# A hybrid decoder step: the recurrent end states computed at the end of the attention loop, and taken in by ScalarE and GpSimd

### What does this kernel compute?

```python
def step(S, inp):                       # one chunk of the recurrence
    qc, kc, vc, gc = inp
    cum = jnp.cumsum(gc, axis=2)
    ...
    last = cum[:, :, -1:, :]
    S_new = jnp.exp(last[:, :, 0, :])[..., None] * S \
            + jnp.einsum('bhsd,bhse->bhde', kc * jnp.exp(last - cum), vc)
    return S_new, o
...
oc = _rmsnorm(oc, hgrn_g) * jax.nn.silu(gc)
o = jnp.concatenate([oa, of, oc], axis=-1) @ w_out     # output projection
x = x + o
x = x + 0.5 * _swiglu(_rmsnorm(x, norm_ffn2_g[l]), ffn2_w_gate[l], ffn2_w_up[l], ffn2_w_down[l])
```

### What was edited?

The products of the prompt's end state move from block 26 to behind the last block's scores, and those of the samples' states from block 27 to behind the last turned outputs, ahead of the output projection. VectorE still decays the samples' states in block 27 (`decay_states`). ScalarE copies the samples' products out of PSUM during the output projection, one after each of its first three pairs of output tiles, and GpSimd adds them to the states. SyncE issues the weights of the output projection first, then waits for the states, stores them, and goes on with the second feed-forward. The spread values of the new tokens move to other columns of `P`.

```diff
 def ring_units():
-            if i == END0 + 2:
-                order += [(L, "prompt_state")]
-            if i == END0 + 3:
-                order += [(L, "states", j) for j in range(3)]
...
-        order += [(L, "weights", q, u) for u in range(3)] + [(L, "values", q), (L, "out", q)]
+        order += [(L, "prompt_state")] + [(L, "weights", q, u) for u in range(3)] + [(L, "values", q), (L, "out", q)]
+        order += [(L, "states", j) for j in range(3)]
...
+        state_sums = P[:, 0:3 * 512].rearrange("p (j b e) -> p j b e", j=3, b=DB)
-        spread_values = [x[0:NS, 0:512] for x in (b[0], P[:, T["qc"] * NT:], P[:, T["fc"] * NT:], b[3], b[2])]
+        spread_values = [P[0:NS, at:at + 512] for at in ((T["kf"] + 2) * NT, T["qc"] * NT, T["qc"] * NT + 512, T["qc"] * NT + 1024, (T["ic"] + 2) * NT)]
...
 SyncE
+                sp.wait_ge(keys_turned, (L + 1) * BLOCKS * 3)
+                for m in range(4):
+                    wout_chunks(L, m)
                 sp.wait_ge(prompt_state_copied, L + 1)
-                sp.wait_ge(sample_states_done, L + 1)
+                sp.wait_ge(sample_states_done, L * 3 + 3)
                 for j, (hs, p0) in enumerate(((0, 0), (2, 0), (4, 64))):
                     ...
-                sp.wait_ge(keys_turned, (L + 1) * BLOCKS * 3)
-                for m in range(4):
-                    wout_chunks(L, m)
                 with sp.Fori(0, GU) as i:
                     gu_chunk(1, L, i)
...
 GpSimd, behind its last value page
+                pool.wait_ge(states_decayed, L + 1)
+                for j in range(3):
+                    r = slice(0, 128) if j < 2 else slice(64, 128)
+                    pool.wait_ge(*was_read(L, "states", j))
+                    if j:
+                        pool.wait_ge(sample_states_done, L * 3 + j)
+                    pool.tensor_tensor(states[r, j, :, :], states[r, j, :, :], state_sums[r, j, :, :], ALU.add).then_inc(sample_states_done, 1)
...
 ScalarE, in the output projection
+                def copy_state_sums(j):
+                    r = slice(0, 128) if j < 2 else slice(64, 128)
+                    bank = ring_bank(L, "states", j)
+                    act.wait_ge(state_products_ready, L * 3 + j + 1)
+                    act.activation(state_sums[r, j, :, :], PS[r, bank, :].rearrange("p (b e) -> p b e", b=DB), ACT.Copy).then_inc(read_act[bank], 1)
...
                     for k in (2 * p, 2 * p + 1):
                         split_x(L * 3 + 2, xh, k)
+                    if p < 3:
+                        copy_state_sums(p)
                 ffn(1, L, xh if L + 1 < DEPTH else None)
...
 VectorE
-                def sample_states():
-                    for j in range(3):
-                        ...
-                        dve.tensor_tensor(states[r, j, :, :], states[r, j, :, :], PS[r, bank, :].rearrange("p (b e) -> p b e", b=DB), ALU.add).then_inc(read_dve[bank], 1)
...
                     if i == END0 + 3:
-                        copy_prompt_state()
-                    if i == END0 + 4:
-                        sample_states()
+                        decay_states()
...
                 gates(q)
+                copy_prompt_state()
                 prompt_out_lo()
...
 TensorE
                         rec_state_sums()
-                        prompt_states()
-                    if i == END0 + 3:
-                        state_products()
...
+                prompt_states()
                 turn_weights(DB - 1)
                 values(DB - 1)
                 turn_outputs(DB - 1)
+                state_products()
...
+                for j in range(3):
+                    te.wait_ge(*was_read(L, "states", j))
                 ffn(1, L)
```

More of the change, by code:

```diff
@@ L207, with reader @@
 ring_bank = lambda *name: UNIT[name] % RING
-def read_by_act(name):
-    return name[1] == "squares" or name[1] == "keys" and name[3] != 1 or name[1] == "weights" and name[3] == 0
+def reader(name):
+    by_act = name[1] in ("squares", "states") or name[1] == "keys" and name[3] != 1 or name[1] == "weights" and name[3] == 0
+    return "act" if by_act else "dve"
 def ring_reads():
@@ L216, in ring_reads @@
     for name in ring_units():
-        bank, act = ring_bank(*name), read_by_act(name)
-        done[bank, act] = done.get((bank, act), 0) + 1
-        reads[name] = done[bank, act]
+        bank, engine = ring_bank(*name), reader(name)
+        done[bank, engine] = done.get((bank, engine), 0) + 1
+        reads[name] = done[bank, engine]
         previous[name] = last.get(bank)
@@ L391, in trunk @@
             sem(n) for n in ("end_keys_ready", "end_keys_turned", "end_keys_copied", "rec_out_ready", "rec_squares_ready", "rec_mean_squares_ready", "rec_rstd_ready", "rec_out_done", "mixed_ready"))
-        spread_values_ready, sample_states_done, states_in = (sem(n) for n in ("spread_values_ready", "sample_states_done", "states_in"))
+        spread_values_ready, states_decayed, states_in = (sem(n) for n in ("spread_values_ready", "states_decayed", "states_in"))
+        sample_states_done = sem("sample_states_done")
         prompt_state_ready, prompt_state_copied, state_products_ready = (sem(n) for n in ("prompt_state_ready", "prompt_state_copied", "state_products_ready"))
@@ L397, in trunk @@
         read_dve = [sem(f"read_dve{j}") for j in range(RING)]
-        was_read = lambda *name: ((read_act if read_by_act(name) else read_dve)[ring_bank(*name)], READS[name])
+        was_read = lambda *name: ((read_act if reader(name) == "act" else read_dve)[ring_bank(*name)], READS[name])
         pads_cleared, decode_queries_ready, sample_sums_taken = (sem(n) for n in ("pads_cleared", "decode_queries_ready", "sample_sums_taken"))
@@ L1521, in copy_prompt_state, with decay_states @@
                     give(prompt_state_copied)
+                def decay_states():
                     dve.wait_ge(rec_out_ready, L + 1)
@@ L1527, in copy_prompt_state @@
                     ch.catch_up()
-                def sample_states():
-                    for j in range(3):
-                        r = slice(0, 128) if j < 2 else slice(64, 128)
-                        bank = ring_bank(L, "states", j)
-                        dve.wait_ge(state_products_ready, L * 3 + j + 1)
-                        dve.tensor_tensor(states[r, j, :, :], states[r, j, :, :], PS[r, bank, :].rearrange("p (b e) -> p b e", b=DB), ALU.add).then_inc(read_dve[bank], 1)
-                    for j in range(3):
-                        dve.wait_ge(*was_read(L, "states", j))
-                    give(sample_states_done)
+                    give(states_decayed)
                 def rec_outputs():
```

### Where does the old version spend its time?

How to read it: one execution, slowest core, us unless ns; L and a number is a source line. 1 busy time by engine, 2 the same in 40 slices (tenths; PEclk the granted TensorE clock), 3 DMA queues, 4 the chain that set the end, 5 groups by cost and what they waited for, 6 DMA issues and landing times. The chain is left out here.

```text
span 1720.1 us, 35333 instructions
## 1 busy us (share of the span) xinstructions
PE 1608.1 (93%) x13333; PEld 1492.0 (87%) x13333; DVE 1059.7 (62%) x1800; ACT 666.5 (39%) x969; POOL 160.6 (9%) x329
## 2 busy tenths in 40 slices
PE   6999999979989689999999999999799887999998
PEld 6999999966666489999999999999567666999997
DVE  6666557646576476665566665666556755766654
ACT  4333332436453443333343333425554442433323
POOL 0000000022424200000000000000233431000000
PEclk9999999989999799999999999999898997999999
DMA  6544455556757444444444444554766773544444
GB/s 199 155 154 153 136 152 131 147 188 206 236 180 242 146 147 147 146 147 139 154 156 153 153 141 143 157 143 121 226 211 206 218 216 120 170 153 150 140 141 141
DMA packets 282107, 282.34 MB, mean 164 GB/s; under 512 B 42894, under 2 KB 270918, under 8 KB 281862
## 3 DMA queue, kind: packets, MB, share of 16 engines
q1 hardware_dynamic: 266210, 234.28, 44.8%
q0 software_dynamic: 14464, 46.48, 8.5%
q10 hardware_dynamic: 1316, 0.03, 0.1%
HBM read 274.34 MB, written 6.40 MB: 163 GB/s over the span
## 5 line engine op out<-in xcount | busy, mean ns | idle before, releaser
L1647 PE MATMUL PS<-xh,whi 128*128 128x320 f32 x1840 | 576.0, 313 | 12.7 <-DVE xl L965 7.0
L1647 PE MATMUL PS<-xl,whi 128*128 128x320 f32 x1840 | 569.2, 309 | 0.0
L1647 PE MATMUL PS<-xh,wlo 128*128 128x320 f32 x1840 | 569.2, 309 | 0.0
L644 ACT ACTIVATE whi<-raw 128x2048 fp32r<-128x2048 f32 (+2 forms) x181 | 331.1, 1829 | 571.5 <-PE PS L1647 566.9
L956 DVE TENSOR_TENSOR wlo<-raw,whi 128x2048 fp32r<-128x2048 f32 (+2 forms) x181 | 395.3, 2184 | 235.2 <-ACT whi L644 233.0
L1647 PEld LDWEIGHTS PS<-xh,whi 128*128 128x128 f32 x1840 | 346.1, 188 | 15.9 <-DVE wlo L956 10.1
L1647 PEld LDWEIGHTS PS<-xh,wlo 128*128 128x128 f32 x1840 | 346.1, 188 | 1.5
L1647 PEld LDWEIGHTS PS<-xl,whi 128*128 128x128 f32 x1840 | 345.9, 188 | 0.0
L1647 PE MATMUL PS<-hh,whi 128*128 128x320 f32 x704 | 217.7, 309 | 0.0
L1647 PE MATMUL PS<-hl,whi 128*128 128x320 f32 x704 | 217.5, 309 | 0.0
L1647 PE MATMUL PS<-hh,wlo 128*128 128x320 f32 x704 | 217.5, 309 | 0.0
(11 more groups left out here) (262 smaller groups left out, 1793.6 us busy)
## 6 DMA issues: line engine op xcount, KB each, us to landing
raw<-in_ffn_w_gate SPq DMA_DIRECT2D x45, 1024.0 KB
raw<-in_ffn_w_up SPq DMA_DIRECT2D x45, 1024.0 KB
raw<-in_ffn_w_down SPq DMA_DIRECT2D x32, 1024.0 KB
key_pages<-in_cache_moba_k SPq DMA_DIRECT2D x128, 192.0 KB, 2.8
value_pages<-in_cache_moba_v POOLq DMA_DIRECT2D x128, 192.0 KB, 3.2
raw<-in_w_in SPq DMA_DIRECT2D x46, 512.0 KB
key_pages<-in_cache_fox_k SPq DMA_DIRECT2D x128, 160.0 KB, 3.5
value_pages<-in_cache_fox_v POOLq DMA_DIRECT2D x128, 160.0 KB, 3.8
```

Of the source, the lines that this page charges most:

```text
L644: act.activation(whi[s][:, 0:nk, 0:w], raw[s][:, 0:nk, 0:w], ACT.Copy).then_inc(hi_done[s], 1)
L1647: last = te.matmul(out, w[wslot][r, kt, cols], x[r, at, :], start=start and n == 0 and m == 0, stop=stop and n == len(ktiles) - 1 and m == 2)
```

### How fast was the old version?

| | before |
|---|---|
| median of 3 runs | 1723.29 us (1721.86 to 1725.35) |
| profiled execution: its time, its span | 1721.82 us, 1720.1 us |
| busy: TensorE, VectorE, ScalarE, GpSimd | 1608.1, 1059.7, 666.5, 160.6 us |
| mean granted clock of TensorE | 0.966 |
| granted clock at 570 to 640 us: 560:580, 580:590, 590:600, 600:610, 610:620 | 0.93, 0.67, 0.50, 0.95, 1.00 |

### What did the forecast say?

At the end of attention TensorE's stream sets the time up to sequence 6's values, then the last value pages. Terms -4.6 + 0.5 + 8.6 + 1.5 + 2.0 = +8.0 us a layer, +16 us for two: 1739 us, range 1728 to 1750.

### Faster or slower?

The edit cost 1.0% of the run time.

| | before | after |
|---|---|---|
| median | 1722.57 us (1721.53 to 1725.35, 4 runs) | 1740.62 us (1739.64 to 1744.09, 4 runs) |
| ratio | | 1.0101 (95%: 1.0084 to 1.0119) |
| profiled execution: time, span | 1721.82, 1720.1 us | 1739.8, 1738.1 us |
| busy: TensorE, VectorE, ScalarE, GpSimd | 1608.1, 1059.7, 666.5, 160.6 us | 1617.9, 1062.2, 669.3, 167.3 us |
| mean granted clock of TensorE | 0.966 | 0.959 |

The kernel is about 18 us slower. The timeline of SyncE's queue after the change, first layer, answers the earlier trace rows: all six state stores now stand ahead of the gate load.

What follows compares the result with a forecast made beforehand.

Steps and rivals of the forecast that it cites:

- largest term: Before the second feed-forward: gate load issued at about 630.5 instead of 621.94, behind third state and six stores; +8.6 us a layer.
- TensorE loses the prompt's and the samples' state products: End of each layer's attention: products of 0.97 and 3.7 us leave, with VectorE's additions and copies; about 4.6 us earlier.
- The samples' products overrun the wait at the tail: Before the output projection: about 6 us at clock 0.50 against a 3.60 us wait, full clock sooner; +0.5 us.
- The stores ahead in the queue: At the first gate load of the second feed-forward: small packets of the stores ahead add perhaps 1.5 us a layer.
- A long idle halves the clock: Around the delayed gate load: an idle of over 10 us should halve TensorE's clock again, +2 us a layer.

### Why was the prediction right?

The forecast was 1739 us and the kernel took 1740.62. Its largest term held: the first gate weights of the second feed-forward are asked for only after the last sample state has been copied, added and stored, and ScalarE already waited for that load. The trace shows the load issued at 631.71 instead of 621.94 us, and ScalarE's wait for it at 10.21 instead of 2.40 us. This is the main cause: with the changed kernel's gate load alone moved ahead of the state wait, the time came back to 0.9993 of the kernel before, from 1.0101. The forecast gave this term 8.6 us a layer. Counted from the last split of output weights, the load went out 8.9 us later in both layers, and its weights were split 8.6 and 9.0 us later.

The other terms, point by point:

- *TensorE loses the prompt's and the samples' state products while it is the pacing engine, which gives back 4.6 us a layer.* Mis-sized: 2.8 and 3.8 us came back. The 3.7 us that the samples' products filled were not all work on the path. The third of them had itself waited 0.75 us, until 553.46, for VectorE's copy of older outputs, which ended at 553.3. After the change that copy ends at 553.1, and the turning of keys that stands in their place waits 1.74 us for it. TensorE ran toward nearly the same release, so of the 3.7 us 2.0 came back in the first layer and 1.4 in the second. With VectorE's copy done earlier, ahead of the small operations for the gates of a new sequence, 3.6 and 4.2 us came back at this place. The same wait stood at five more places in each layer, in the kernel before too; without it (8.6 us in the first layer of the changed kernel, 0.3 with the early copy) the kernel with the gate load moved became 13.6 us faster.
- *The samples' products overrun the wait at the tail, but the clock returns earlier: +0.5 us.* Near: +0.4 and -0.7 us. They took 5.38 us where about 6 were estimated, and from 600 to 604 us the granted clock was 1.00, against 0.86 before.
- *The stores ahead in the queue delay the gate load by 1.5 us more.* It didn't happen: from issue to split it took 5.64 us (631.71 to 637.35), against 6.00 before. The cost of the stores is the time of their issue: in the kernel before with only the stores moved behind the output weights, the first gate weights were split 3.6 us later in each layer, and the kernel took 1.0032 times its time.
- *A long idle halves the clock, +2 us.* The clock did fall to 0.50 (636 to 644 us). Up to the next gate split the two layers lost only 0.7 us each; part of the low stretch lies in the idle itself, which is already counted.
- *Not foreseen.* GpSimd's additions of 1.5 to 1.6 us run beside VectorE's additions in the output projection, which then take 1.45 instead of 0.49 us. TensorE's wait behind them grew from 1.01 to 1.95 us, and its clock then fell for a while, to a mean of 0.63 from 612 to 616 us. Between the second and the last split of output weights each layer lost 2.5 us, about 1.0 by the wait and the rest by the clock. With one column added instead of 512, the kernel with the gate load moved was 3.8 us faster.

So the sum per layer was -4.6 + 0.5 + 8.6 + 1.5 + 2.0 = +8.0 us in the forecast, and -3.3 - 0.1 + 8.8 + 0.7 + 2.5 = +8.6 us on the chip, as means of the two layers, each term rounded (the 8.8 has the queue in it). Another 0.4 us a layer came ahead of the place of the change. Errors of size, the gain too large and the queue and the clock too dear, were made up for by the contention that was missing. That the total was closer than its parts is luck.

### What carries over to other kernels?

In an engine that issues transfers in order, a wait put ahead of a load delays that load, whatever it is for: look at the first load behind each wait that is moved, and at whether anyone already waits for it. An engine that never idles for long may still be held by another one. Before counting removed work as gained, see which release the next instruction waits for and when that came: of 3.7 us taken off TensorE here, 1.4 to 2.0 us came back. One execution can differ from another by several us before the change acts, so what a stage gained is counted from an event just ahead of it. Work handed to GpSimd to relieve VectorE is not free while VectorE runs additions of its own on the path.

### What did the runs show of the hardware?

An addition of 128x320 on VectorE took 0.49 us alone and 1.45 to 1.47 us when a GpSimd addition of 128x512 or 64x512 (1.50 to 1.64 us) was under way. It ended about 0.35 us after GpSimd's, in all three places of the first layer. In the kernel after, second place:

```profile
617.00 1.64 POOL L638 TENSOR_TENSOR states<-states,P 128x512 f32<-128x512 f32 x1 [7.53 <-ACT P L898]
617.01 0.48 DVE L986 TENSOR_TENSOR tmp<-X 128x320 f32<-128x320 f32 x1
617.53 1.47 DVE L987 TENSOR_TENSOR sqsum<-sqsum,tmp 128x320 f32<-128x320 f32 x1
```

The Trainium skill, page "SBUF — State Buffer", section "Who interferes with whom", says that a VectorE instruction with two inputs in SBUF contends with a GpSimd instruction that reads SBUF. The same page of the Trainium skill, section "Summary: rules for kernel authors", says that of the two the later one to issue is blocked until the first finishes. The trace agrees for the addition into `sqsum`, which started 0.53 us after GpSimd's: 1.47 us, until GpSimd was through. It doesn't show it for the squaring that started 0.01 us after GpSimd's start and took 0.48 us; GpSimd's spans are rough in a profile, so whether it had begun to read by then stays open.

The samples' products, 10 matmuls of 64x512, took 5.38 us at a granted clock of 0.50, where the same work spanned 3.7 us with a wait of 0.75 at a clock of 1.00. The price of work moved into a slow stretch is to be taken at that stretch's clock.

The same wait of TensorE was not always followed by a lower clock. In the three kernels that have GpSimd's full additions (the changed one, the one with the gate load moved, and that with the early copy) TensorE waited 1.95 to 1.97 us in the second pair of the output projection, six times in all. Behind four of these waits the granted clock fell toward 0.50 (means of 0.57 to 0.67 over 4 us), and the step to the last split of output weights took 10.8 us. Behind the other two it stayed at 1.00, and the step took 9.3 us. What decided between them no run shows.
